# Delta heads of a six-layer stack on one NeuronCore: two steps of the value convolution move to the end of the head ahead

**Profiler page.** The page is one execution under the profiler, slowest core; times in us unless marked ns, Lnnn a source line. Parts: engine busy times, 40 slices in busy tenths (PEclk is TensorE's granted clock), DMA queues, the critical chain, the costliest instruction groups (busy, mean ns, idle before and its releaser), DMA issues.

```text
span 2710.2 us, 41985 instructions
## 1 busy us (share of the span) xinstructions
PE 2662.8 (98%) x13878; PEld 2135.0 (79%) x13878; DVE 1385.6 (51%) x2452; ACT 1226.7 (45%) x1908; POOL 1076.0 (40%) x803
## 2 busy tenths in 40 slices
PE   8999999999999899999999999999999999999999
PEld 6887777777777677788887888887788877888886
DVE  7435333687778567787755321128753444222126
ACT  5334434455554455565544433235564553333234
POOL 5544333333333342443434544444412213544442
PEclk9999999999999999999999999999999999999999
DMA  4332222212111222222222333332211212333331
GB/s 159 101 101 83 80 70 77 70 55 63 33 60 51 65 71 63 86 78 69 71 70 85 101 95 93 99 109 89 78 39 47 62 31 70 107 95 93 98 103 55
DMA packets 59643, 211.89 MB, mean 78 GB/s; under 512 B 6688, under 2 KB 7072, under 8 KB 59552
## 3 DMA queue, kind: packets, MB, share of 16 engines
q1 hardware_dynamic: 57744, 206.89, 25.5%
q10 hardware_dynamic: 1520, 2.75, 0.3%
q0 software_dynamic: 288, 1.05, 0.1%
HBM read 208.57 MB, written 2.10 MB: 78 GB/s over the span
## 4 chain that ended last, share of the span: by engine, by line
PE 70%; DVE 5%; issue 2%; ACT 2%; POOL 0%; DVEq 0%; POOLq 0%; ACTq 0%
PE bank L1327 18%; PE bank L1329 17%; PE bank L1328 17%; PE bank L3344 2%; PE bank L1455 2%; PE bank L3338 1%; PE bank L424 1%; PE bank L426 1%; PE bank L425 1%; DVE activations_low L454 1%; PE bank L1480 1%; PE bank L2194 1%; PE bank L3329 1%; PE bank L3332 1%; PE bank L3330 1%
## 5 line engine op out<-in xcount | busy, mean ns | idle before, releaser
L374 POOL TENSOR_TENSOR weights_low<-weights_raw,weights_high 128x512 fp32r<-128x512 f32 x776 | 1043.6, 1368 | 1443.1 <-ACT weights_high L358 1418.7
L1327 PE MATMUL bank<-activations_high,weights_high 128*128 128x512 f32 x2912 | 1178.9, 405 | 30.4 <-POOL weights_low L374 14.5
L1329 PE MATMUL bank<-activations_high,weights_low 128*128 128x512 f32 x2912 | 1139.9, 391 | 0.0
L1328 PE MATMUL bank<-activations_low,weights_high 128*128 128x512 f32 x2912 | 1139.8, 391 | 0.0
L1327 PEld LDWEIGHTS bank<-activations_high,weights_high 128*128 128x128 f32 x2912 | 549.4, 189 | 163.3 <-issue 18.8
L1329 PEld LDWEIGHTS bank<-activations_high,weights_low 128*128 128x128 f32 x2912 | 549.2, 189 | 116.8
L1328 PEld LDWEIGHTS bank<-activations_low,weights_high 128*128 128x128 f32 x2912 | 550.0, 189 | 108.9 <-issue 6.7
L358 ACT ACTIVATE weights_high<-weights_raw 128x1024 fp32r<-128x1024 f32 x384 | 403.7, 1053 | 282.0 <-PE bank L1329 275.0
L2975 DVE TENSOR_TENSOR mixed<-bank,mixed 128x512 f32 (+1 forms) x48 | 33.2, 692 | 193.9 <-PE bank L1329 193.9
L2919 ACT ACTIVATE to_split<-work 128x512 f32<-128x512 f32 x64 | 40.5, 632 | 181.5 <-DVE work L2961 181.5
L2961 DVE SCALAR_TENSOR_TENSOR work<-bank,rstd 128x512 f32<-128x512 f32 x64 | 44.2, 690 | 140.2 <-PE bank L1329 134.1
(11 more groups left out here) (471 smaller groups left out, 3314.1 us busy)
## 6 DMA issues: line engine op xcount, KB each, us to landing
weights_raw<-weights SPq DMA_DIRECT2D x388, 512.0 KB, 3.6
out_t<-residual SPq DMA_DIRECT2D x8, 256.0 KB, 2.1
residual<-x_t ACTq DMA_DIRECT2D x2, 512.0 KB, 7.6
residual<-x_t POOLq DMA_DIRECT2D x2, 512.0 KB, 10.1
work<-p_t ACTq DMA_DIRECT2D x2, 512.0 KB, 4.6
const<-consts SPq DMA_DIRECT2D x1, 713.0 KB, 12.8
const<-consts SPq DMA_DIRECT2D x1, 321.0 KB, 11.8
root<-positions ACTq DMA_DIRECT2D x1, 256.0 KB, 3.3
```

The source lines that it names most:

```text
L374: K.nc.gpsimd.tensor_tensor(K.w_lo[:, s, part], K.raw[:, s, part], K.w_hi[:, s, part].bitcast(F32), ALU.subtract).then_inc(K.job_sems["low ...
L1327: K.nc.tensor.matmul(dst, wh, K.act_hi[:, t, :], start=k == 0, stop=False)
L1328: K.nc.tensor.matmul(dst, wh, K.act_lo[:, t, :], start=False, stop=False)
L1329: ins = K.nc.tensor.matmul(dst, wl, K.act_hi[:, t, :], start=False, stop=k == len(tiles) - 1)
```

**Old kernel.**

| what | value |
|---|---|
| median of three runs | 2710.59 us (2709.77 to 2711.96) |
| the profiled execution's own time | 2711.97 us |
| its span, first to last instruction | 2710.2 us |
| TensorE busy over the span | 98% |
| VectorE, ScalarE, GpSimd busy | 51%, 45%, 40% |
| granted TensorE clock, mean | 0.997 |

**Reference program.**

```python
qkv = jax.nn.silu(causal_conv(qkv, w_conv))        # 4 taps, per channel
q, k, v = jnp.split(qkv, 3, axis=-1)
q = q * lax.rsqrt(jnp.sum(q * q, axis=-1, keepdims=True) + EPS) * (1.0 / math.sqrt(d))
k = k * lax.rsqrt(jnp.sum(k * k, axis=-1, keepdims=True) + EPS)
...
L = jnp.where(strict, jnp.einsum('bhnid,bhnjd->bhnij', k_beta, k) * decay, 0.0)
T = lax.linalg.triangular_solve(eye + L, ...)
u = T @ v_beta
w = T @ (k_beta * jnp.exp(g_cum)[..., None])
...
v_new = u_c - w_c @ state
o = qd @ state + qk_c @ v_new
state = state * jnp.exp(gl)[..., None, None] + jnp.einsum('bhck,bhcv->bhkv', kd, v_new)
```

**Patch.** On VectorE alone. A new generator `value_ends` holds the last two steps of the value convolution. The first two come from `convolutions(j, (2,))`, of which the code now takes two steps behind `normalize`: ahead of head 0, and at the end of each head that has a next one. Inside the head `value_ends` takes the place of the full generator: its first step stands where the first stood, its second where the second and third stood, and the place behind `kt`, where the fourth stood, is gone.

```diff
+    def value_ends(j):
+
+        u, t = b.u[:, 2, :], b.t[:, 2, :]
+        for n in range(2, 4):
+            ins = v.scalar_tensor_tensor(t, u[:, n:n + S], b.taps[:, 8 + n:9 + n], t, ALU.mult, ALU.add)
+            if n < 3:
+                step(ins)
+            else:
+                ins.then_inc(K.sem("gdn_conv"), 1)
+            yield
+
...
     normalize()
+    take(convolutions(0, (2,)), 2)
...
-        conv_v, conv = convolutions(i, (2,)), convolutions(i + 1, (0, 1)) if more else swa_angles(e)
+        conv_v, conv = value_ends(i), convolutions(i + 1, (0, 1)) if more else swa_angles(e)
...
                 ring.read("grow", v.tensor_tensor(b.qd, b.x[:, 0, :], ring.bank("grow")[:, :], ALU.mult))
-                take(conv_v, 2)
+                take(conv_v, 1)
...
                 ring.read("kt", v.tensor_tensor(b.kd, src, b.dt[:, :, GC - 1:GC].broadcast_to([P, NG, P]), ALU.mult))
-                take(conv_v, 1)
...
             select(i + 1)
             normalize(i)
+            take(convolutions(i + 1, (2,)), 2)
```

**Effect.** Run time stayed within half a per cent, up by 0.14%.

Medians over the runs: 2714.88 us (2712.76 to 2716.58, 22 runs) against 2711.00 us for the kernel before (2709.72 to 2713.93, 22 runs) on the same chip. The ratio is 1.0014, 95% interval 1.0008 to 1.0020: 3.9 us slower, and by the bound of 0.2% no change.

What follows compares the result with a forecast made beforehand. TensorE sets the time, and the seams between heads decide. Bare seams 1.3 + 1.6 and two clock drops 3.2 sum to 6.1 us, added to the median 2710.59: 2716.7 us, range 2712.6 to 2719.0.

Steps and rivals of the forecast that it cites:

- Level 1, worth 0: Steps leaving level 1 inside the head: VectorE gets some 2 us, TensorE nothing; value 0, at most 1.0 us.
- The place behind L1940, worth 0: Inside the head, a 0.75 us step replaces one of 0.48; TensorE's filler covers it: value 0, otherwise 2.2 us.
- The bare seams, +1.31 and +1.61: Ahead of head 0 and between heads 0 and 1, the moved steps delay TensorE by 1.31 and 1.61 us.
- The covered seams, worth 0: Six later seams: VectorE's idle time hides the moved steps with 0.20 us to spare; value 0, bound 1.8 us.
- waits on register values: A wait on a register value before each moved step at the covered seams, about 0.1 us, would eat the cover.
- Two drops of the clock, +3.2: Stalls of 2.1 and 2.2 us at the two bare seams each drop TensorE's clock, 1.6 us a drop.
- The rival with drops failing to come: At the bare seams one clock drop or both fail to come: 2715.1 us with one, 2713.5 with none; chance 0.36.
- jump back stalled: VectorE's loop branch exposes a code fetch, L1934 1.8 us late five times: 9 us, 2725.8; chance 0.03.
- held unseen: VectorE holds L1455 in levels 1 and 2 within the 0.38 us before weight loads; half freed gives 2707.4; chance 0.03.

Runs made afterwards that it cites:

- the third step: The change with three steps of each value convolution at the seam instead of two: 2720.08 us, 8.6 above the kernel before (1.0031).
- the version ahead of both: The kernel before with steps moved only at the five later seams, and GpSimd's second product waiting for the first head's decay: 2707.56 us against 2711.51 (0.9986).

**Why the prediction came out as it did.**

2716.7 us was predicted, in a range of 2712.6 to 2719.0; it is 2714.9. The main mechanism was right; that the total came so close is in part luck. Point by point:

1. *Level 1, worth 0.* Right: L1455 waited for VectorE there neither before nor after. Heads 1 to 6 are 0.92 us shorter in all, but the difference stands elsewhere, before VectorE's L2020 (L2031 now), a copy near the end of a head, and the L1843 (L1854) ahead of it. The kernel before in heads 1 and 2, then the change in head 2:

```profile
629.82 0.29 DVE L2020 COPY work<-bank 128x128 f32<-128x128 f32 x1 [0.47 <-DVE work L1843]
...
672.41 0.29 DVE L2020 COPY work<-bank 128x128 f32<-128x128 f32 x1 [0.24 <-DVE work L1843]
...
677.06 0.74 DVE L1854 SCALAR_TENSOR_TENSOR work<-work 128x512 f32<-128x512 f32 x1
677.92 0.29 DVE L2031 COPY work<-bank 128x128 f32<-128x128 f32 x1
```

   The gap is 0.47 us in head 1 and 0.23 to 0.24 in heads 2 to 6 before, and 0.12 in all six after: 0.93 us less in all, 0.35 of it in head 1. The moved steps are not needed for it: with the shorter loop and nothing moved the gap is 0.03 us in head 1 and 0.12 in the others, and its 43.3 us a head without the wait of 0.80 are 42.5 too. What makes the gap stays open. What the steps are worth in level 1, 0.7 to 0.8 us a head where the mask product meets GpSimd and is the one to wait, is in neither profile of the kernel before and could not be read from it.
2. *The place behind L1940, worth 0.* Right: no wait of TensorE came up there.
3. *The bare seams, +1.31 and +1.61.* The second was right: 2.17 us of waiting against 2.2, 1.53 more than before. The first is the term that was mis-sized: +3.41 instead of +1.31. The step that failed is "GpSimd has been idle for 19.57 us when it starts its product at 648.02, seams included, so I take the undisturbed value". That row stands in the loop; the prologue has another product, L374, 0.92 us behind the normalisation, and 0.48 + 0.75 us put there run into it. The bound that I set, 1.67 instead of 0.75 for one step, was close for the one that was hit (1.48 for 0.48); the other 1.1 us fell on the normalisation itself, whose own collision hangs on the clock at 541 us, so that part is not the change's in every execution.
4. *The covered seams, worth 0.* Right, and so were its parts: gap 0.53 for 0.57, cover 0.33 for 0.20. The waits on register values, put at about 0.1 each, did not show: in the loop too the two steps stand 0.04 us apart (687.53 + 0.48, then 688.05). By the sentence on the trace alone (VectorE idle 0.86) one would have taken 0.86 and been wrong; the third step showed it.
5. *Two drops of the clock, +3.2.* One came in the profile, at +1.6 (L1480's second group stands 12.98 us behind the first, 11.39 where there is no drop), and behind the stall that was 4.21 us. At the seams, behind stalls of 1.9 to 2.2 us, the size on which the forecast rested, the clock dropped once (1.89 us) in eight cases over all profiles (the others 1.92, 2.11, 2.11, and 2.15 to 2.17 four times); at 2.93, 4.21, 4.21 and 5.00 each time. The rival with drops failing to come was the better reading for the second seam. The same stall does both: the one of 1.5 us at 541 us dropped the clock in five of fourteen profiles. That agrees with the rule that the prediction cites from the Trainium skill (TensorE: Matmul & The Clock Gate, section "What's actually happening"), that the gate does not start with the kernel, so that the point of its change varies between runs.
6. *What was not in the sum.* Behind the last head the kernel before had two separate spells of low clock, the changed one a single long one that lies partly over a wait of 3.8 us, where it costs nothing: windows 904 to 908 and 908 to 912 are at 0.78 and 0.80 before, 0.50 and 0.94 after, and the wait for L374 at 905.96 is 1.27 us instead of 2.00. From the last L1480 to the end it is 1842.7 us before and 1840.7 after. Three kernels with nothing moved in the later heads (the prologue's seam alone, the shorter loop, the later product) have the long spell as well, at 1840.7, 1841.2 and 1840.7 us, so it does not need the moved steps. That the kernel before fell on the dearer pattern in both of its profiles, and with GpSimd's product cut once more (1842.6), is not explained.

The sum as the profiles have it: -0.54 (TensorE reaches the first seam earlier, in an execution that kept its clock at 541 us) + 3.41 + 1.59 + 1.53 - 0.92 - 1.92 = +3.15 us, the 3.1 us between the two spans. The total came near the forecast of +6.1 because a term 2.1 us too small stood against a drop of 1.6 that failed to come, and 0.92, 1.92 and 0.54 us that the sum did not have. That these partly cancel is luck, and so is that 2714.9 is next to the prediction's 2715.1 for one drop.

The two other rivals fell: no jump back stalled (VectorE had its 0.86 us before L1946 at each later seam), and L1455 was not held unseen (its gap before the weight load is the same 0.38 us).

**What to carry to other kernels.**

An engine's idle time in one place says nothing about the prologue: look at the other engines' rows at each place that a change touches, not at one of its kind. Moving work into every seam costs more at the two where the engine is already waited for than it brings at the six where it had idle time; split the kinds of seams and move the work only where it is covered. A wait that the view gives to a releaser can hide the waiter's own branch and steps; only an experiment that overruns the cover shows how much of it is real. And where a variant of the order costs more than foreseen, compare the durations of its instructions with those before, and then blame the order: a meeting of two engines that the new order happens to bring looks just like it.

**What the runs showed of the hardware.**

- Where VectorE and GpSimd met on SBUF operands, one instruction of one of them was longer by most of the other's time: L1851 1.48 instead of 0.48 us, the normalisation's pair 2.39 instead of 1.29, L1961 1.51 instead of 0.42; or, the other way, L1781 1.57 instead of 1.28 and the pair L374 3.01 instead of 2.52. With several in a row both engines were longer: in the changed kernel's prologue L374's pair took 3.06 us beside VectorE's 2.39 and 1.48.
- Which one waits went by the recorded starts: for L1961 beside L1781 GpSimd was longer up to a start of VectorE 0.013 us behind its own, and VectorE from there on (0.013 to 0.05 us behind in the loops, 0.13 to 0.25 with more filler). L1934, which reads PSUM, took its 1.12 us beside the running L374 in the kernel before.
- Half a microsecond between two engines, which in the fourteen profiles goes with a drop of TensorE's clock 16 us earlier, decided 1.1 us. A profile of one execution shows one of the two orders only.
- Low clock over a stall cost nothing here: with the long spell behind the last head, part of it over the wait of 3.8 us, the stretch to the end is 1840.7 us, with one short one (the version ahead of both) 1840.4; with two short ones, one behind that wait and one behind the next, it is 1842.7.
